# Split products with their moving and output columns addressed from the last to the first

### What does this kernel compute?

```python
def swiglu(x, w_up, w_down):
    gate, up = jnp.split(x @ w_up, 2, axis=-1)
    return (jax.nn.silu(gate) * up) @ w_down

def hybrid_mixer(h, w_in, rel_bias, w_branch_a, w_branch_b, w_out, pos):
    proj = h @ w_in
    ...
    merged = gate_a * (ya @ w_branch_a) + gate_b * (yb @ w_branch_b)
    return merged @ w_out

def reference(x, ...):
    for l in range(DEPTH):     # 2
        x = x + 0.5 * swiglu(rms_norm(x, ffn1_norm[l]), ffn1_w_up[l], ffn1_w_down[l])
        x = x + hybrid_mixer(rms_norm(x, mix_norm[l]), w_in[l], ...)
        x = x + 0.5 * swiglu(rms_norm(x, ffn2_norm[l]), ffn2_w_up[l], ffn2_w_down[l])
    return rms_norm(x, final_norm)
```

### What does the change do?

In `product`, the output and both moving operands get a view whose columns run from the last to the first, a step of -1. The stationary operands are as before. Column j of the moving operand still lands in column j of the output; only the order in which the columns pass is the opposite. The three matmuls, their number, order and waits are the same.

```diff
         def _(pe):
             def product(dst, s_hi, s_lo, m_hi, m_lo, start, stop):
 
+                back = (slice(None), slice(None, None, -1))
+                dst, m_hi, m_lo = dst[back], m_hi[back], m_lo[back]
                 pe.matmul(dst, s_hi, m_hi, start=start, stop=False)
                 pe.matmul(dst, s_hi, m_lo, start=False, stop=False)
                 return pe.matmul(dst, s_lo, m_hi, start=False, stop=stop)
```

### What did one profiled run look like?

How to read it: one execution, slowest core, us unless ns; L and a number is a source line. 1 busy time by engine, 2 the same in 40 slices (tenths; PEclk the granted TensorE clock), 3 DMA queues, 4 the chain that set the end, 5 groups by cost and what they waited for, 6 DMA issues and landing times.

```text
span 1188.3 us, 15620 instructions
## 1 busy us (share of the span) xinstructions
PE 1174.7 (99%) x5632; PEld 965.4 (81%) x5632; DVE 717.5 (60%) x992; ACT 561.7 (47%) x767; POOL 59.6 (5%) x70
## 2 busy tenths in 40 slices
PE   8999999999999999999999999999999999999997
PEld 5888888888888888888888888878888888888885
DVE  4555556756766665555575555577557566655555
ACT  6444445555534544444464444465554445444342
POOL 3300003000200000000000000200002000000000
PEclk9999999999999999999999999999999999999999
DMA  9966555653434465555545555655443435655551
GB/s 269 288 208 205 181 204 176 206 177 109 141 130 154 152 211 186 194 178 199 187 164 193 182 187 195 230 177 177 142 142 107 164 138 177 213 191 197 179 174 36
DMA packets 145594, 211.47 MB, mean 178 GB/s; under 512 B 7648, under 2 KB 112272, under 8 KB 145296
## 3 DMA queue, kind: packets, MB, share of 16 engines
q1 hardware_dynamic: 142960, 206.33, 51.8%
q0 software_dynamic: 1920, 3.20, 1.2%
q10 hardware_dynamic: 672, 1.37, 0.4%
HBM read 209.77 MB, written 4.19 MB: 180 GB/s over the span
## 4 chain that ended last, share of the span: by engine, by line
PE 90%; DVE 4%; ACT 3%; issue 2%; DMA 0%; ACTq 0%; POOLq 0%; POOL 0%; DVEq 0%
PE bank L1017 28%; PE bank L1019 27%; PE bank L1018 27%; PE bank L1200 2%; PE bank L1173 2%; PE bank L1103 2%; DVE w_lo L721 1%; PE bank L1185 1%; ACT w_hi L522 1%; ACT a_hi L530 1%; DVE a_lo L745 1%; PE bank L1163 1%; ACT probs L540 1%; PE bank L1055 1%; DVE qk_raw L924 0%
## 5 line engine op out<-in xcount | busy, mean ns | idle before, releaser
L721 DVE TENSOR_TENSOR w_lo<-raw,w_hi 128x2048 fp32r<-128x2048 f32 x190 | 440.0, 2318 | 243.3 <-ACT w_hi L522 243.2
L522 ACT ACTIVATE w_hi<-raw 128x2048 fp32r<-128x2048 f32 x190 | 363.7, 1918 | 252.4 <-PE bank L1019 238.3
L1017 PE MATMUL bank<-w_hi,a_hi 128*128 128x512 f32 (+1 forms) x1152 | 460.5, 400 | 1.5 <-DVE probsT L803 0.4
L1019 PE MATMUL bank<-w_hi,a_lo 128*128 128x512 f32 (+1 forms) x1152 | 446.7, 388 | 0.0
L1018 PE MATMUL bank<-w_lo,a_hi 128*128 128x512 f32 (+1 forms) x1152 | 445.7, 387 | 0.0
L1017 PEld LDWEIGHTS bank<-w_hi,a_hi 128*128 128x128 f32 x1152 | 216.7, 188 | 49.5 <-issue 5.8
L1019 PEld LDWEIGHTS bank<-w_hi,a_lo 128*128 128x128 f32 x1152 | 216.4, 188 | 45.5
L1018 PEld LDWEIGHTS bank<-w_lo,a_hi 128*128 128x128 f32 x1152 | 217.0, 188 | 39.0
L1017 PE MATMUL bank<-w_hi,hT_hi 128*128 128x512 f32 x352 | 138.2, 393 | 0.4 <-DVE hT_lo L810 0.4
L1019 PE MATMUL bank<-w_hi,hT_lo 128*128 128x512 f32 x352 | 137.1, 389 | 0.0
L1018 PE MATMUL bank<-w_lo,hT_hi 128*128 128x512 f32 x352 | 137.0, 389 | 0.0
(11 more groups left out here) (89 smaller groups left out, 655.6 us busy)
## 6 DMA issues: line engine op xcount, KB each, us to landing
raw<-ffn_w_up_dram SPq DMA_DIRECT2D x172, 512.0 KB, 4.5
raw<-w_in_dram SPq DMA_DIRECT2D x92, 512.0 KB, 4.4
raw<-ffn_w_down_dram SPq DMA_DIRECT2D x88, 512.0 KB, 3.9
raw<-w_out_dram SPq DMA_DIRECT2D x16, 512.0 KB, 3.6
raw<-w_branch_b_dram SPq DMA_DIRECT2D x8, 512.0 KB, 3.8
bias_rows<-na_rel_bias_dram POOLq DMA_DIRECT2D x24, 128.0 KB, 6.1
bias<-bias_rows SPq DMA_DIRECT2D x2, 1536.0 KB, 8.6
raw<-ffn_w_up_dram SPq DMA_DIRECT2D x8, 256.0 KB, 6.0
```

The costliest lines, as they stand in the source:

```text
L522: act.activation(w_hi[slot][:, :], raw[slot][:, :], ACT.Copy).then_inc(hi_done, 1)
L721: dve.tensor_tensor(w_lo[slot][:, :], raw[slot][:, :], w_hi[slot][:, :].bitcast(F32), ALU.subtract).then_inc(lo_done, 1)
L1017: pe.matmul(dst, s_hi, m_hi, start=start, stop=False)
L1019: return pe.matmul(dst, s_lo, m_hi, start=False, stop=stop)
```

### How fast was the old version?

| | before |
|---|---|
| time, median of 3 runs | 1188.75 us (1188.12 to 1189.02) |
| profiled execution | 1190.11 us |
| its span, first to last instruction | 1188.3 us |
| mean granted TensorE clock, share of full speed | 0.998 |
| PE matmuls busy | 1174.7 us (99%), 5632 instructions |
| PE weight loads busy | 965.4 us (81%), 5632 instructions |
| DVE (VectorE) busy | 717.5 us (60%) |
| ACT (ScalarE) busy | 561.7 us (47%) |
| DMA | 211.47 MB, mean 178 GB/s |

### What did the forecast say?

The prediction took TensorE to bound the kernel, its three product lines holding 82% of the 1188.3 us chain. With the same matmuls and both address directions equally quick, the change sums to zero: 1188.8 us, range 1186 to 1260.

### Faster or slower?

Run time went up by 1.9%.

| | before | after |
|---|---|---|
| time, median | 1188.75 us (1188.12 to 1189.02) | 1211.39 us (1211.13 to 1211.43) |
| span of the profiled execution | 1188.3 us | 1209.3 us |
| mean granted TensorE clock | 0.998 | 0.998 |

The kernel became slower: ratio 1.0191, 95% interval 1.0173 to 1.0209, which is 22.6 us. The change adds two lines to the source, so L1017, L1018 and L1019 of before are L1019, L1020 and L1021 of after.

What follows compares the result with a forecast made beforehand.

Steps and rivals of the forecast that it cites:

- a price at each start: At each of the 4,656 product matmuls: a few ns more would cost 4,656 times that; 5 ns gives +23 us.
- two clocks for a column: Descending columns, unpaired in reading or writing: about 970 us more, near 2160 us; such loss, whole or part, three in ten.
- That TensorE sets the end, and that each product's step is paid in full: Three product lines hold 82% of the 1188.3 us chain; in steady state matmuls follow without gap, 0.227 us each.
- That nothing could become quicker, as the columns already went at one per clock: Product matmuls: 0.42 ns a column, one per 2.4 GHz period; of 227 ns some 214 are columns, 13 fixed.
- That both address streams count down as freely as up, so that the sum is zero: Moving and output addresses of the products: if both generators count down as they count up, 1188.8 us.
- The argument that two adjacent words remain adjacent: Column pairing in the products: adjacent words stay adjacent when read downwards, so most likely no change, 1188.8 us.
- any non-contiguous access pattern slows matmuls significantly: PSUM page, cited for the two-clock loss; whether step -1 counts as such, no row of the case shows.

### Why the prediction held in its range and missed its likeliest case

The main cause of the measured outcome: TensorE is busy for 99% of the span, and a matmul of 512 columns whose moving operand is read from high to low addresses in SBUF takes 233 ns from start to start instead of 227. Over the 4,560 such matmuls this made the kernel 22.6 us slower (1211.39 us for 1188.75). With only the moving operands reversed the kernel took 1211.74 us, with only the output reversed 1189.96 us.

The prediction gave no change, 1188.8 us, as the likeliest outcome, and a range of 1186 to 1260 us. The measured time lies in the range because the range left room for a loss; neither of the two ways to a loss that the prediction named (a price at each start, two clocks for a column) is the one that was measured, so that much is luck.

- **That TensorE sets the end, and that each product's step is paid in full: right.** The prediction took this from the chain of waits, 82% of it the three product lines. The short steps of the products grew by 24.8 us in all and the span by 21.0 us; some 3.7 us came off elsewhere, half of it an earlier first product (13.0 us for 14.9 us after the start of the span).
- **That nothing could become quicker, as the columns already went at one per clock: right for 512 columns, not for 256.** Issued as pairs of 256 columns, descending matmuls took 118.4 ns each from start to start and ascending ones 119.9 ns; the kernels took 1224.62 and 1238.40 us. The kernel changed here has only 96 matmuls of 256 columns, so this was worth nothing in it (96 times 1.5 ns is 0.14 us).
- **That both address streams count down as freely as up, so that the sum is zero: this step failed, for one of the two.** The output may be written downwards: 227 ns from start to start, time ratio 1.0007 (0.9997 to 1.0016). Reading the moving operand downwards is what costs: 233 ns, ratio 1.0200 (1.0183 to 1.0217). The prediction had treated the two alike, since no row of the trace shows a descending operand.
- **That a few ns at each start would cost 4,656 times that, 5 ns making +23 us: the sum came out so by luck, its reason did not.** 22.6 us over 4,656 matmuls is 4.9 ns. But the price isn't one for starting: with twice as many starts, each of 256 columns, addressing downwards made the kernel 13.8 us quicker than the same kernel addressed upwards. From 256 to 512 columns a step grows by 107 ns upwards (120 to 227) and by about 115 ns downwards (118.4 to 233.4). As an estimate, on a straight line through the two sizes, a descending column costs about 0.45 ns where an ascending one costs 0.42 ns, and the part that does not depend on columns is between 3 and 4 ns where it was 13. Two sizes can't show that the line is straight, and at 256 columns the weight loads, which fill 98% of the span, may hold the step as well; that division is not shown.
- **That a descending column might lose its pairing and take two clocks, near 2160 us: wrong in size and in place.** A descending matmul of 512 columns costs under 3% more (233.4 ns for 227), not 100%. Nor does it lie in the words: with the four columns of each 16 bytes read downwards and the groups upwards the kernel took 1188.74 us, with the groups downwards and their columns upwards 1211.50 us. The argument that two adjacent words remain adjacent was right; what changes is the order of the groups.
- **The pages.** The Trainium skill, page "PSUM — Partial Sum Buffer", section "Specifications (TRN2)", says that any non-contiguous access pattern slows matmuls significantly. An output with step -1 is not such a case here: with it alone reversed the matmuls took 390 ns as before. The Trainium skill, page "SBUF — State Buffer", section "Specifications (TRN2)", gives lines of 16 bytes, of which at least two hits are wanted for full bandwidth. It says nothing of the order. In every kernel run here the four words of a group are read one after the other, so the hits to a line are the same in number; with the words of each group reversed the matmul took 390 ns as before, with the groups descending it took 397 ns. The number of hits alone does not explain that.

Contention with the other engines is not the cause: in the changed kernel the median distance of two starts at 512 columns is 233 ns whether VectorE and ScalarE are both busy or neither is. Nor is the clock, 0.998 of full speed in both runs. Why a falling order of groups is dearer at 512 columns and cheaper at 256 isn't settled; only two lengths and one group size were run.

### What carries over to other kernels?

Where TensorE is the bound, and its matmuls have 512 columns, let the moving operand's addresses rise over the columns, and put a needed reversal on the output side: the same reversal cost 22.8 us on the moving operands alone (1211.74 us for 1188.94 on the same chip) and nothing measurable on the output alone. Reversing the four float32 columns of each 16 bytes was free (1188.74 us); other orders inside 16 bytes were not run. Before a small loss per instruction is booked as a fixed price, run another length: the price of some 6 ns at 512 columns was a gain of 1.5 ns at 256.

### What did the runs show of the hardware that was not expected?

- The direction of the moving read is not neutral, and its sign depends on the length: 233 ns downwards for 227 upwards at 512 columns, 118.4 for 119.9 at 256. At 256 columns, too, it is the moving side: 118.4 ns with only the moving operands reversed, 119.8 ns with only the output.
- The direction of the accumulation into PSUM is neutral: at 512 columns 227 ns from start to start and 390 ns a record, either way.
- Splitting each 512-column matmul into two, upwards, costs 49.5 us (1238.40 us for the 1188.94 us of the kernel before on the same chip); with the halves addressed downwards it costs 35.7 us (1224.62 us).
